# A hybrid decoder trunk: every norm's inverse root as exp(-0.5 ln(.)) on ScalarE

## The chip, the cores and the metric

The kernel runs as one program on the 8 cores of one Trainium2 chip. Each core works alone on 2048 tokens of one of the two sequences; nothing is exchanged. The time is the device time of the slowest core, in microseconds (us); less is better. The engines are TensorE (PE, with its weight loads PEld), VectorE (DVE), ScalarE (ACT), GpSimd (POOL) and SyncE (SP).

## What is computed

Two layers over x (2, 8192, 1024), conditioned by a vector c. Layer 0 mixes tokens with a Conformer convolution, layer 1 with a pooling mixer; each is followed by a SwiGLU FFN of width 2816, and one RMS norm ends the stack. The reference, cut to what matters:

```python
def rms_norm(x, g):
    return x * lax.rsqrt(jnp.mean(x * x, axis=-1, keepdims=True) + EPS) * g

def layer_norm(x, g, b):
    mu = jnp.mean(x, axis=-1, keepdims=True)
    var = jnp.mean(jnp.square(x - mu), axis=-1, keepdims=True)
    return (x - mu) * lax.rsqrt(var + EPS) * g + b

for i in range(2):
    h = modulate(rms_norm(x, norm_mix_g[i]), sh_m, sc_m)
    y = conformer_conv(h, ...) if i == 0 else multiscale_pool(h, ...)   # the first has a layer_norm inside
    x = x + (1.0 + g_m) * y
    h = modulate(rms_norm(x, norm_ffn_g[i]), sh_f, sc_f)
    x = x + (1.0 + g_f) * ((silu(h @ w_gate) * (h @ w_up)) @ w_down)
return rms_norm(x, final_g)
```

## The kernel before

The channels lie on the 128 partitions in 8 chunks, the tokens along the free axis. The residual x stays on chip. The tokens of a core, with a short overlap, are cut into five token tiles of 384 to 432 columns (`TILES`, mostly 416). There are six kinds of norm, each done once per token tile, 30 in all: `a1` (before the convolution module), `a3` (the LayerNorm inside it), `f0` (before the first FFN), `pm` (before the pooling mixer), `f1` (before the second FFN) and `fin` (the last).

**The order.** `order()` writes one list of steps by hand, weaving tracks by estimated lengths. Each engine walks the same list and executes the steps that are its own, strictly in that order; semaphores join them. So a wait of an engine holds back whatever follows in its part of the list. Steps of a norm are `sq` (8 squares on ScalarE, L933), `st` (8 matmuls with a matrix of 1/1024 that sum over channels and broadcast the mean square to all partitions, L753; for the LayerNorm also the mean, L749), `rt`, `rc` and 8 scalings (`sc`, or `ln` for the LayerNorm, `y` for the last).

**A norm before.** At `rt`, ScalarE runs a one-column dummy Sqrt (L942) that draws its function table in ahead of time, then waits for `st` and computes Sqrt(mean square + eps) from PSUM into a buffer `RS` (L958), and runs a one-column dummy of SiLU or sigmoid (L960), which draws the next table in. For the LayerNorm it first copies the mean (L953), runs the dummy at L954, waits for VectorE's variance (L1109, L1111) and takes the root in place (L956). At `rt` VectorE waits for the root and computes the reciprocal of the first half of the columns (L1113); at `rc`, which may stand later in the list, that of the second half (L1119). There are two `RS` buffers, one for `a3` and `pm`, one for the other kinds. Then come the scalings on VectorE: L1133 for `f0`, `f1` and `pm`, where ScalarE then applies scale and shift (L983, and L978 for a few columns); L1145 for `a1`, which goes straight to TensorE; L1160 for `a3`, after a centring on VectorE (L1158, tiles 0 and 1) or on GpSimd (L645, tiles 2 to 4), with ScalarE's SiLU behind it (L989); L1218 for `fin`, whose result is stored.

**Around it.** TensorE's matmuls are L769 and L772 (first pointwise product), L786 (convolution), L800 (second pointwise product), L814, L825 and L840 (gate, up and down of the FFN), L854, L871 and L874 (pooling mixer: projection and pooling bands), L726 (conditioning). VectorE adds results into x (L1209) and multiplies gate and up (L1203, L1166). ScalarE does the SiLUs and sigmoids (L1015, L1009), the convolution's evictions (L1023) and the mixer's (L1039). Weights come through three slots: `wt` (layer, piece) is three DMAs of GpSimd's queue, behind a wait until the slot is free; `ada` i is one DMA of conditioning weights. GpSimd executes `ada`, `w1`, `w2`, `wt`, `pool` and the centring; the first loads stand ahead of its walk through the list.

Of the kernel before, what the change touches and what calls it, by code (L numbers as in the profile page):

```python
# [14 lines left out]
NCH = 8  # L15
# [126 lines left out]
def first_order():  # L142


    nxt = norm("a1", 1)
    out = sq("a1", 0) + [("mods", 2), ("st", "a1", 0), ("rt", "a1", 0), ("rc", "a1", 0), ("mods", 3), ("der", 0, "mix")]
    out += [("sc", "a1", 0, c) for c in range(NCH)] + EARLY
    out += sq("a1", 1) + nxt[:3] + [("mods", 0)] + nxt[3:] + [("mods", 1), ("der", 0, "sh"), ("bw", 0)]
    for t in EARLY:
        out += [("glu",) + t[1:], ("mask", t[1])]  # L150
    out += [("pw1", 0, 1), ("pw1", 1, 1), ("bw", 1), ("pw1", 2, 0), ("mask", 2)]
    nxt = norm("a1", 2)
    out += sq("a1", 2) + [("pw1", 3, 0), ("mask", 3)] + nxt[:2] + [("pw1", 2, 1)] + nxt[2:] + [("pw1", 3, 1)]
    for j in TILES[2:]:
        steps = [[("pw1", oc, j)] + BLOCKS.get((oc, j), []) for oc in range(4)]
        if j + 1 < NTL:
            nxt = sq("a1", j + 1) + norm("a1", j + 1)
            out += nxt[:8] + steps[0] + nxt[8:11] + steps[1] + nxt[11:14] + steps[2] + nxt[14:17] + steps[3] + nxt[17:]
        else:
            for oc in range(4):  # L160
                out += steps[oc] + [("cm", oc // 2, 2 * (oc % 2) + q) for q in range(2)]
    base = [(oc, j) for oc in (4, 5) for j in TILES]
    base += [(oc, j) for js in (TILES[:3], TILES[3:]) for oc in (6, 7) for j in js]
    after = {i: [] for i in range(len(base))}
    for c, at in enumerate(((1, 2), (3, 4), (5, 6), (8, 9), (10, 11), (13, 14), (16, 16), (18, 18))):
        if c in (6, 7):
            after[at[0] - 1].append(("halo", c))
        for g in range(NG):
            after[at[g // 4]].append(("conv", c, g, 0))
    for c, at in ((2, 3), (3, 5), (4, 7), (5, 10), (6, 12), (7, 15)):  # L170
        for q in range(4):
            after[at + q // 2].append(("cm", c, q))
    for at, t in HELD.items():
        after[at].append(t)
    after[8] += [("mods", 9), ("der", 0, "ffn")]
    after[15].append(("mods", 10))
    for i, t in enumerate([("xb", j, c) for j in TILES for c in range(NCH)]):
        after[8 + i // 4].append(t)
    for i, (oc, j) in enumerate(base):
        out += [("bw", oc // 2)] if j == 0 and oc % 2 == 0 else []  # L180
        out += [("pw1", oc, j)] + ([("mask", oc)] if j == 0 else []) + after[i]
        if i >= 17:
            out += sq("a3", 0)[2 * (i - 17):2 * (i - 16)]
    out += [("conv", 6, g, 1) for g in range(NG)] + sq("a3", 0)[6:] + lnorm(0)[:2]
    return out + [("conv", 7, g, 1) for g in range(NG)]


def order():

    out = first_order()  # L190
    out += [("rc", "a3", 0), ("w2", 1), ("ada", 11), ("wt", 0, 0), ("wt", 0, 1)]
    before = None
    first = [t for c in range(NCH) for t in (("ln", 0, c), ("sq", "a3", 1, c))]
    for k in range(NTL + 3):
        tracks = []
        if 2 <= k < NTL + 2:
            tracks += [(norm("f0", k - 2)[:2], AFTER, AFTER), (norm("f0", k - 2)[2:], AFTER + 0.1, AFTER + 0.5)]
        if k < NTL:
            tracks.append((lnorm(k) if k else first, 0.3 if k > 1 else 0, 0.95))
        if 1 <= k < NTL - 1:  # L200
            tracks.append((sq("a3", k + 1), 0.6, 1))
# [70 lines left out]
    j = NTL - 1  # L272
    return out + ffn_unit(None, before, "fin") + norm("fin", j)[:3] + [("y", j, c) for c in range(NCH)]


def build_nc():
# [14 lines left out]
    with contextlib.ExitStack() as st:  # L291
# [116 lines left out]
        UNIT_I = {u: i for i, u in enumerate(UNITS)}  # L408
        RING = [(L, p) for L in (0, 1) for p in range(NP)]
        RING_SLOT = [0, 1, 2, 0, 1, 2, 1, 2, 0, 1, 2, 0]  # L410

# [25 lines left out]
        act_mean = Ev(sem("act_mean"), TILES)  # L437
        act_rt = Ev(sem("act_rt"), of("rt"))
        act_tb = Ev(sem("act_tb"), TBS)
# [9 lines left out]
        dve_var = Ev(sem("dve_var"), [(j, i) for j in TILES for i in range(2)])  # L449
        dve_rs = Ev(sem("dve_rs"), of("rc"))  # L450
        dve_cen = Ev(sem("dve_cen"), [s for s in of("ln") if s[1] < 2])
# [80 lines left out]
        with nc.Block() as block:  # L532
# [53 lines left out]
            def _(e):  # L586
# [74 lines left out]
                w1(2)  # L661
                ada(4)
                ada(5)
                for s in ALL:
# [19 lines left out]
            def _(e):  # L684
                def bank_free(s):

                    i = BANKED_I[s]
                    if i >= 4:
# [11 lines left out]
                        elif t[:2] == ("st", "a3"):  # L700
                            e.wait_ge(act_mean.sem, act_mean.at[t[2]])
                        elif t[0] == "st":
                            e.wait_ge(act_rt.sem, act_rt.at[("rt",) + t[1:]])
                        else:
                            e.wait_ge(dve_x.sem, dve_x.at[t])
# [197 lines left out]
            def _(e):  # L903
# [31 lines left out]
                def root(s):  # L935
# [5 lines left out]
                    if k != "a3":  # L941
                        e.activation(DUM[:, 0, of("rt").index(s):][:, :1], EPSB, AF.Sqrt)  # L942
                    e.wait_ge(pe_stat.sem, pe_stat.at["st", k, j])
# [8 lines left out]
                    if k == "a3":  # L952
                        e.copy(MEAN[:, :n], bank_of(("st", k, j))[:, :n]).then_inc(act_mean.sem, 1)  # L953
                        e.activation(DUM[:, 1, of("rt").index(s):][:, :1], EPSB, AF.Sqrt)  # L954
                        e.wait_ge(dve_var.sem, dve_var.at[j, 1])
                        e.activation(rs[:, :n], rs[:, :n], AF.Sqrt, bias=EPSB[:, 0:1]).then_inc(act_rt.sem, 1)  # L956
                    else:
                        e.activation(rs[:, :n], bank_of(("st", k, j))[:, :n], AF.Sqrt, bias=EPSB[:, 0:1]).then_inc(act_rt.sem, 1)  # L958
                    if k != "fin" or j < NTL - 1:
# [111 lines left out]
            def _(e):  # L1071
# [30 lines left out]

                def recip(s):
                    _, k, j = s
                    n = ncols(k, j)
                    rs = rs_buf(k)
                    if k == "a3":
# [3 lines left out]
                        e.tensor_tensor(rs[:, :n], bank_of(("var", k, j))[:, :n], rs[:, :n], ALU.subtract).then_inc(dve_var.sem, 1)  # L1111
                    e.wait_ge(act_rt.sem, act_rt.at[s])
                    e.reciprocal(rs[:, :n // 2], rs[:, :n // 2])  # L1113

                def recip_rest(s):
                    _, k, j = s
                    n = ncols(k, j)
                    rs = rs_buf(k)
                    e.reciprocal(rs[:, n // 2:n], rs[:, n // 2:n]).then_inc(dve_rs.sem, 1)  # L1119

# [6 lines left out]
                def scaled(s):  # L1127
                    _, k, j, c = s
                    n = ncols(k, j)
                    if c == 0:  # L1130
                        e.wait_ge(dve_rs.sem, dve_rs.at["rc", k, j])
                    tb = tb_free(s)
                    e.tensor_tensor(cols(tb, n), xv(k, j, c), cols(rs_buf(k), n), ALU.mult).then_inc(dve_tb.sem, 1)  # L1133

                def modulated(s):
# [5 lines left out]
                    if c == 0:  # L1141
                        e.wait_ge(dve_rs.sem, dve_rs.at["rc", k, j])
                        if j == 0:
# [4 lines left out]
                def ln(s):  # L1148
                    _, j, c = s
                    n = ncols("a3", j)  # L1150
                    if c == 0:
                        e.wait_ge(dve_rs.sem, dve_rs.at["rc", "a3", j])
                    tb = TB[TBS_I[s] % 2]
# [58 lines left out]
                def final(s):  # L1212
                    _, j, c = s
                    n = ncols("fin", j)
                    if c == 0:
                        e.wait_ge(dve_rs.sem, dve_rs.at["rc", "fin", j])
                    e.wait_ge(act_sq.sem, act_sq.at["sq", "fin", j, c])
# [9 lines left out]
                for s in ALL:  # L1227
# [6 lines left out]
                    elif s[0] == "rt":  # L1234
                        recip(s)
                    elif s[0] == "rc":
                        recip_rest(s)
                    elif s[0] == "sc":
# [189 lines left out]
```

## Time and profile before

| | us |
|---|---|
| three runs | 1416.55, 1422.00, 1429.78 |
| median | 1422.0 |
| the profiled execution | 1415.6 |
| its span on the slowest core (core 1), first to last instruction | 1413.8 |
| spans of the eight cores | 1404.5 to 1413.8 |
| mean granted TensorE clock of the cores | 0.960 to 0.967 |

The profile is of one execution. Busy time is the time in which an engine had an instruction of its own running. A wait is put down to the instruction that released it. A "stage" below is a stretch of that execution's span. The clock column is the share of full clock that TensorE was granted, between 0.5 (1.2 GHz) and 1 (2.4 GHz).

### The profile page before, as it was taken

How to read it: one execution, taken by the hardware profiler on the slowest of the kernel's cores; microseconds unless marked ns; L12 is line 12 of the kernel's file. 1: busy time of each engine (PE TensorE's matmuls, PEld its weight loads, DVE VectorE, ACT ScalarE, POOL GpSimd, SP SyncE). 2: the span in 40 equal slices, each digit the busy share in tenths (PEclk: the TensorE clock that was granted, in tenths of full speed). 3: DMA queues.
4: the chain of work that ended last, by engine and by line, in shares of the span. 5: the costliest groups of instructions: out<-in, count | busy, mean ns of one | idle time of the engine just before them, and what ended most of it. 6: DMA issues, size and time to landing. Idle time of an engine off the chain costs nothing.

```text
span 1413.8 us, 23868 instructions; the slowest of 8 cores (1404.5 to 1413.8 us)
## 1 busy us (share of the span) xinstructions
PE 1294.0 (92%) x8312; PEld 724.7 (51%) x8312; DVE 767.0 (54%) x1231; ACT 537.6 (38%) x985; POOL 68.3 (5%) x101
## 2 busy tenths in 40 slices
PE   2699987679999999999999978889999999999996
PEld 1346654235555555555555544555555555555552
DVE  2356643656666644444444566678444444445767
ACT  2452577776544311111112677886111111113343
POOL 1000000021020000000000000000000000000000
PEclk9889998779999999999999999999999999999998
DMA  9995773860002307569330031135050402200222
GB/s 201 243 150 85 131 127 61 144 117 1 1 1 32 58 1 123 91 93 140 78 58 1 1 55 36 24 69 88 3 90 1 68 1 29 39 1 1 51 92 97
DMA packets 51025, 94.86 MB, mean 67 GB/s; under 512 B 20448, under 2 KB 42080, under 8 KB 42976
## 3 DMA queue, kind: packets, MB, share of 16 engines
q0 software_dynamic: 17680, 74.51, 30.7%
q1 hardware_dynamic: 33232, 18.83, 5.6%
q8 instruction: 72, 1.18, 0.3%
q14 instruction: 41, 0.34, 0.1%
HBM read 144.11 MB, written 8.39 MB: 108 GB/s over the span
## 4 chain that ended last, share of the span: by engine, by line
PE 77%; ACT 6%; DVE 5%; DMA 5%; issue 4%; SPq 1%; POOL 1%; DVEq 0%; ACTq 0%; POOLq 0%
PE ps L825 21%; PE ps L814 20%; PE ps L840 19%; DMA sb<-adaw 4%; PE ps L772 3%; PE ps L769 3%; PE ps L800 3%; PE ps L786 2%; PE ps L753 2%; ACT sb L933 1%; DVE sb L1209 1%; ACT sb L983 1%; PE ps L854 1%; PE ps L726 1%; SPq L549 1%
## 5 line engine op out<-in xcount | busy, mean ns | idle before, releaser
L1209 DVE SCALAR_TENSOR_TENSOR sb<-ps,sb 128x416 f32<-128x416 f32 (+2 forms) x560 | 347.4, 638 | 35.6 <-PE ps L800 10.4
L814 PE MATMUL ps<-sb 128*128 128x416 bf16 (+2 forms) x1760 | 355.0, 343 | 4.3 <-ACT sb L983 3.9
L825 PE MATMUL ps<-sb 128*128 128x416 bf16 (+2 forms) x1760 | 352.1, 341 | 0.0
L840 PE MATMUL ps<-sb 128*128 128x416 bf16 (+2 forms) x1760 | 346.6, 336 | 5.2 <-DVE sb L1209 3.3
L1203 DVE TENSOR_TENSOR sb<-ps,sb 128x416 bf16<-128x416 f32 (+2 forms) x220 | 128.5, 584 | 401.8 <-PE ps L825 367.4
L1015 ACT ACTIVATE sb<-ps 128x416 f32<-128x416 f32 (+2 forms) x220 | 112.0, 510 | 565.6 <-PE ps L814 561.8
L814 PEld LDWEIGHTS ps<-sb 128*128 128x128 bf16 x1760 | 169.7, 97 | 147.9 <-issue 10.5
L825 PEld LDWEIGHTS ps<-sb 128*128 128x128 bf16 x1760 | 168.5, 96 | 143.6 <-issue 2.3
L840 PEld LDWEIGHTS ps<-sb 128*128 128x128 bf16 x1760 | 168.5, 97 | 139.3 <-issue 9.7
L933 ACT ACTIVATE sb<-sb 128x416 bf16<-128x416 f32 (+5 forms) x240 | 120.9, 537 | 98.9 <-DVE sb L1209 42.5
L983 ACT ACTIVATE sb<-sb 128x416 bf16<-128x416 f32 (+2 forms) x120 | 85.9, 730 | 49.7 <-DVE sb L1133 49.5
L800 PE MATMUL ps<-sb 128*128 128x416 bf16 (+1 forms) x320 | 68.5, 362 | 11.8 <-ACT sb L989 7.8
L769 PE MATMUL ps<-sb 128*128 128x416 bf16 (+1 forms) x320 | 68.8, 354 | 11.4 <-DMA sb<-w 5.4
L1113 DVE RECIPROCAL sb<-sb 128x208 f32<-128x208 f32 (+3 forms) x30 | 43.3, 1443 | 57.1 <-ACT sb L958 52.5
L1133 DVE TENSOR_TENSOR sb<-sb 128x416 f32<-128x416 f32 (+2 forms) x120 | 68.5, 583 | 5.9 <-ACT sb L983 4.8
L772 PE MATMUL ps<-sb 128*128 128x416 bf16 (+1 forms) x320 | 66.9, 354 | 0.0
L1166 DVE SCALAR_TENSOR_TENSOR sb<-ps,sb 128x416 bf16<-128x416 f32 (+1 forms) x40 | 26.0, 651 | 74.4 <-ACT sb L1009 74.4
L1009 ACT ACTIVATE sb<-ps,sb 128x416 f32<-128x416 f32 (+1 forms) x40 | 24.2, 608 | 79.5 <-PE ps L772 65.3
L800 PEld LDWEIGHTS ps<-sb 128*128 128x128 bf16 x320 | 31.8, 100 | 44.0 <-issue 20.9
L786 PE MATMUL ps<-sb 128*128 128x258 bf16 (+2 forms) x400 | 42.1, 265 | 11.4 <-DVE sb L1182 6.7
L753 PE MATMUL ps<-sb 128*128 128x416 bf16 (+3 forms) x240 | 51.9, 362 | 0.6 <-ACT sb L933 0.4
L769 PEld LDWEIGHTS ps<-sb 128*128 128x128 bf16 x320 | 31.1, 100 | 37.7 <-issue 17.6
(68 smaller groups left out, 747.8 us busy)
## 6 DMA issues: line engine op xcount, KB each, us to landing
sb<-adaw POOLq DMA_DIRECT2D x24, 1024.0 KB, 10.9
sb<-wg POOLq DMA_DIRECT2D x8, 1024.0 KB, 10.4
sb<-wu POOLq DMA_DIRECT2D x8, 1024.0 KB, 16.8
sb<-wd POOLq DMA_DIRECT2D x8, 1024.0 KB, 21.2
sb<-x POOLq DMA_DIRECT2D x4, 1664.0 KB, 57.4
sb<-w POOLq DMA_DIRECT2D x6, 1024.0 KB, 19.5
y<-sb SPq DMA_DIRECT2D x3, 1664.0 KB, 5.6
sb<-sb SPq DMA_DIRECT2D x48, 65.5 KB, 3.1
```

Of the source, the lines that this page charges most:

```text
L753: m = e.matmul(bank[:, :n], ONESD, sq_buf(k, j)[:, c, :n], start=c == 0, stop=c == NCH - 1)
L769: e.matmul(pa[:, :n], w[:, kc, jj * 128:(jj + 1) * 128], HA[:, kc, a:a + n], start=kc == 0, stop=kc == NCH - 1)
L772: m = e.matmul(pg[:, :n], w[:, kc, 256 + jj * 128:256 + (jj + 1) * 128], HA[:, kc, a:a + n], start=kc == 0, stop=kc == NCH - 1)
L800: m = e.matmul(cols(bank_of(s), n), W2[:, kc, do * 128:(do + 1) * 128], uv("f0", j, kc), start=kc == 0, stop=kc == NCH - 1)
L814: m = e.matmul(cols(pair_banks(s)[0], n), ring[slot_of(L, p)][0][:, kc, fi * 128:(fi + 1) * 128], uv(k, j, kc), start=kc == 0, stop=kc == ...
L825: m = e.matmul(cols(pair_banks(s)[1], n), ring[slot_of(L, p)][1][:, kc, fi * 128:(fi + 1) * 128], uv(k, j, kc), start=kc == 0, stop=kc == ...
L840: m = e.matmul(bank_of(s)[:, :n], ring[slot_of(L, p)][2][:, fi, do * 128:(do + 1) * 128], z[:, fi, :n], start=fi == 0, stop=fi == nf - 1)
L933: e.activation(cols(sq_buf(k, j)[:, c], n), src, AF.Square).then_inc(act_sq.sem, 1)
L983: e.activation(dst, src, AF.Identity, bias=sh[:, c:c + 1], scale=gm[:, c:c + 1]).then_inc(act_tb.sem, 1)
L1015: e.activation(sg[:, :n], pair_banks(s)[0][:, :n], AF.Silu).then_inc(act_sg.sem, 1)
L1203: e.tensor_tensor(z[:, fi, :n], pair_banks(s)[1][:, :n], SG[PAIR_I[g] % 2][:, :n], ALU.mult).then_inc(dve_z.sem, 1)
L1209: e.scalar_tensor_tensor(xv(k, j, c), cols(bank_of(s), n), gate, xv(k, j, c), ALU.mult, ALU.add).then_inc(dve_x.sem, 1)
```

## The change

ScalarE computes ln(v + eps) into `RS` where it computed the root, waits for its own result and computes exp(-0.5 times that) in place. Both reciprocal halves on VectorE and the step `rc` are gone; VectorE's, and with it the scalings', wait is now for ScalarE's second result. VectorE's part of `rt` is only the LayerNorm's variance. The PSUM bank of the sum is released by the Ln, as by the Sqrt before. The dummies ahead are Ln instead of Sqrt; the dummy behind stands after the Exp. Besides, a function `behind` takes `rc` out of the finished list and moves a weight load behind the step that frees its slot where it stood ahead of it; the load of piece (0, 1) and the conditioning blocks 4 and 5 change their places; the dummies' buffer is carved earlier. The diff, cut to its core:

```diff
+def behind(steps):
+    out = [s for s in steps if s[0] != "rc"]
+    for t, freed in WEIGHTS_BEHIND:
+        i = out.index(t)
+        if i < out.index(freed):
+            out.remove(t)
+            out.insert(out.index(freed) + 1, t)
+    return out
...
+RING = [(L, p) for L in (0, 1) for p in range(NP)]
+RING_SLOT = [0, 1, 2, 0, 1, 2, 1, 2, 0, 1, 2, 0]
+WEIGHTS_BEHIND = [(("wt",) + RING[r], ("mix", NTL - 1, NCH - 1) if r == 8 else
+                   ("dn",) + RING[max(i for i in range(r) if RING_SLOT[i] == RING_SLOT[r])] + (NTL - 1, NCH - 1))
+                  for r in range(3, len(RING))] + [(("wt", 0, 2), ("pw2", NTL - 1, NCH - 1))]
...
-    out += sq("a1", 1) + nxt[:3] + [("mods", 0)] + nxt[3:] + [("mods", 1), ("der", 0, "sh"), ("bw", 0)]
+    out += sq("a1", 1) + nxt[:3] + [("mods", 0)] + nxt[3:] + [("mods", 1), ("ada", 4), ("ada", 5), ("der", 0, "sh"), ("bw", 0)]
...
-    out += [("rc", "a3", 0), ("w2", 1), ("ada", 11), ("wt", 0, 0), ("wt", 0, 1)]
+    out += [("rc", "a3", 0), ("w2", 1), ("ada", 11), ("wt", 0, 0)]
...
         if k == 2:
+            tracks.append(([("wt", 0, 1)], 0.3, 0.3))
...
+        DUM = view(carve(3 * 30 * 4), [3, 30], F32)
...
-                ada(4)
-                ada(5)
...
                     if k != "a3":
-                        e.activation(DUM[:, 0, of("rt").index(s):][:, :1], EPSB, AF.Sqrt)
+                        e.activation(DUM[:, 0, of("rt").index(s):][:, :1], EPSB, AF.Ln)
...
-                        e.activation(DUM[:, 1, of("rt").index(s):][:, :1], EPSB, AF.Sqrt)
+                        e.activation(DUM[:, 1, of("rt").index(s):][:, :1], EPSB, AF.Ln)
                         e.wait_ge(dve_var.sem, dve_var.at[j, 1])
-                        e.activation(rs[:, :n], rs[:, :n], AF.Sqrt, bias=EPSB[:, 0:1]).then_inc(act_rt.sem, 1)
+                        e.activation(rs[:, :n], rs[:, :n], AF.Ln, bias=EPSB[:, 0:1]).then_inc(act_ms.sem, 1)
                     else:
-                        e.activation(rs[:, :n], bank_of(("st", k, j))[:, :n], AF.Sqrt, bias=EPSB[:, 0:1]).then_inc(act_rt.sem, 1)
+                        e.activation(rs[:, :n], bank_of(("st", k, j))[:, :n], AF.Ln, bias=EPSB[:, 0:1]).then_inc(act_ms.sem, 1)
+                    e.wait_ge(act_ms.sem, act_ms.at[s])
+                    e.activation(rs[:, :n], rs[:, :n], AF.Exp, scale=-0.5).then_inc(act_rs.sem, 1)
...
-                    e.wait_ge(act_rt.sem, act_rt.at[s])
-                    e.reciprocal(rs[:, :n // 2], rs[:, :n // 2])
-
-                def recip_rest(s):
-                    _, k, j = s
-                    n = ncols(k, j)
-                    rs = rs_buf(k)
-                    e.reciprocal(rs[:, n // 2:n], rs[:, n // 2:n]).then_inc(dve_rs.sem, 1)
...
-                        e.wait_ge(dve_rs.sem, dve_rs.at["rc", k, j])
+                        e.wait_ge(act_rs.sem, act_rs.at["rt", k, j])
```

The last pair stands at the first scaling of every kind of norm.

## Rows read from the trace of the kernel before

**Rows 1.** The page's part 1: the span, and busy time by engine.

```profile
span 1413.8 us, 23868 instructions; the slowest of 8 cores (1404.5 to 1413.8 us)
...
PE 1294.0 (92%) x8312; PEld 724.7 (51%) x8312; DVE 767.0 (54%) x1231; ACT 537.6 (38%) x985; POOL 68.3 (5%) x101
```

**Rows 2.** Stages: length, busy us of PE, PEld, DVE, ACT, POOL, clock, DMA share, GB/s.

```profile
50.00:120.00 70.00, 63.54 (x475) 33.99 (x476) 36.09 (x62) 31.14 (x57) 2.66 (x5) 0.87 0.85 178
230.00:262.00 32.00, 19.38 (x112) 10.13 (x110) 13.58 (x22) 21.22 (x44) 2.65 (x5) 0.63 0.69 108
262.00:320.00 58.00, 42.05 (x204) 19.33 (x203) 37.79 (x61) 39.77 (x70) 11.42 (x12) 0.80 0.69 119
320.00:770.00 450.00, 447.46 (x2841) 245.62 (x2840) 230.54 (x386) 117.11 (x210) 31.68 (x41) 1.00 0.32 53
770.00:960.00 190.00, 164.65 (x1128) 97.79 (x1126) 127.09 (x206) 142.76 (x255) 3.18 (x6) 0.94 0.20 34
...
1350.00:1414.00 64.00, 49.82 (x273) 25.60 (x270) 46.42 (x74) 23.36 (x41) 0.00 (x0) 0.93 0.20 81
```

**Rows 3.** Groups by line, ScalarE: count | busy us, mean ns | idle us before.

```profile
L933 ACT ACTIVATE sb<-sb 128x416 bf16<-128x416 f32 (+5 forms) x240 | 120.9, 537 | 98.9 <-DVE sb L1209 42.5 <-PE ps L753 32.7 <-DMA sb<-x 20.1
...
L960 ACT ACT_TABLE_LOAD x29 | 37.2, 1283 | 0.5
...
L942 ACT ACT_TABLE_LOAD x25 | 32.1, 1283 | 0.4
...
L958 ACT ACTIVATE sb<-ps,sb 128x416 f32<-128x416 f32 (+3 forms) x25 | 14.9, 596 | 16.0 <-PE ps L753 16.0
...
L956 ACT ACTIVATE sb<-sb 128x416 f32<-128x416 f32 (+1 forms) x5 | 3.2, 639 | 0.0
```

**Rows 4.** Groups by line on VectorE.

```profile
L1113 DVE RECIPROCAL sb<-sb 128x208 f32<-128x208 f32 (+3 forms) x30 | 43.3, 1443 | 57.1 <-ACT sb L958 52.5 <-ACT sb L956 4.5
L1119 DVE RECIPROCAL sb<-sb 128x208 f32<-128x208 f32 (+3 forms) x30 | 42.5, 1418 | 0.0
```

**Rows 5.** Waits, whole span: waiter <- releaser: us in total, times, longest.

```profile
PE ps L854 <- ACT sb L983: 19.3, 16, 5.0
```

**Rows 6.** Timeline of the tail: start us, length us, instruction [idle before it].

```profile
1401.86 1.28 ACT L942 ACT_TABLE_LOAD   x1
...
1403.26 0.59 ACT L958 ACTIVATE sb<-ps,sb 128x416 f32<-128x416 f32 x1
1403.95 1.45 DVE L1113 RECIPROCAL sb<-sb 128x208 f32<-128x208 f32 x1 [2.76 <-ACT sb L958]
...
1406.89 4.59 DVE L1218 SCALAR_TENSOR_TENSOR sb<-sb 128x416 f32<-128x416 f32 x8 [0.17 <-DVE sb L1119]
```

**Rows 7.** The same tail, earlier: TensorE's wait for the last product.

```profile
1394.64 0.86 PE L840 MATMUL ps<-sb 128*128 128x416 bf16 x4 [1.31 <-DVE sb L1203]
```

**Rows 8.** ScalarE's waits for VectorE, stretch 818 to 846 us.

```profile
ACT sb L983 <- DVE sb L1133: 5.7, 8, 2.6
```

**Rows 9.** The same, stretch 862 to 896 us.

```profile
ACT sb L983 <- DVE sb L1133: 4.2, 4, 2.3
```

**Rows 10.** The same, stretch 262 to 283 us.

```profile
ACT sb L989 <- DVE sb L1160: 4.7, 4, 2.8
```

**Rows 11.** The same, stretch 896 to 960 us.

```profile
ACT sb L983 <- DVE sb L1133: 5.6, 11, 1.6
```

**Rows 12.** The same, stretch 283 to 320 us.

```profile
ACT sb L989 <- DVE sb L1160: 3.7, 6, 1.0
ACT sb L983 <- DVE sb L1133: 3.0, 3, 2.2
```

**Rows 13.** VectorE's wait for GpSimd, stretch 283 to 320 us.

```profile
DVE sb L1160 <- POOL sb L645: 7.6, 8, 1.5
```

**Rows 14.** Timeline, first LayerNorm: ScalarE stays busy.

```profile
243.29 2.81 ACT L1023 ACTIVATE sb<-ps,sb 128x104 bf16<-128x104 f32 x8
```

**Rows 15.** Timeline, 75 to 78 us: TensorE waits for the third token tile's rows.

```profile
76.64 0.34 PE L769 MATMUL ps<-sb 128*128 128x416 bf16 x1 [1.44 <-DVE sb L1145]
```

More of the change, by code:

```diff
@@ L272, in order @@
     j = NTL - 1
-    return out + ffn_unit(None, before, "fin") + norm("fin", j)[:3] + [("y", j, c) for c in range(NCH)]
+    return behind(out + ffn_unit(None, before, "fin") + norm("fin", j)[:3] + [("y", j, c) for c in range(NCH)])
 def build_nc():
@@ L408, in build_nc @@
         UNIT_I = {u: i for i, u in enumerate(UNITS)}
-        RING = [(L, p) for L in (0, 1) for p in range(NP)]
-        RING_SLOT = [0, 1, 2, 0, 1, 2, 1, 2, 0, 1, 2, 0]
         def sem(name):
@@ L437, in build_nc @@
         act_mean = Ev(sem("act_mean"), TILES)
-        act_rt = Ev(sem("act_rt"), of("rt"))
+        act_ms = Ev(sem("act_ms"), of("rt"))
         act_tb = Ev(sem("act_tb"), TBS)
@@ L449, in build_nc @@
         dve_var = Ev(sem("dve_var"), [(j, i) for j in TILES for i in range(2)])
-        dve_rs = Ev(sem("dve_rs"), of("rc"))
+        act_rs = Ev(sem("act_rs"), of("rt"))
         dve_cen = Ev(sem("dve_cen"), [s for s in of("ln") if s[1] < 2])
@@ L702, in bank_free @@
                         elif t[0] == "st":
-                            e.wait_ge(act_rt.sem, act_rt.at[("rt",) + t[1:]])
+                            e.wait_ge(act_ms.sem, act_ms.at[("rt",) + t[1:]])
                         else:
@@ L1101, in bias, with variance @@
                     e.tensor_tensor(B1E[:, 4 * b:4 * b + 4], bank_of(s)[:, 0:4], pv("b1", 4 * b, 4), ALU.add).then_inc(dve_b1.sem, 1)
-                def recip(s):
+                def variance(s):
                     _, k, j = s
@@ L1141, in modulated @@
                     if c == 0:
-                        e.wait_ge(dve_rs.sem, dve_rs.at["rc", k, j])
+                        e.wait_ge(act_rs.sem, act_rs.at["rt", k, j])
                         if j == 0:
@@ L1151, in ln @@
                     if c == 0:
-                        e.wait_ge(dve_rs.sem, dve_rs.at["rc", "a3", j])
+                        e.wait_ge(act_rs.sem, act_rs.at["rt", "a3", j])
                     tb = TB[TBS_I[s] % 2]
@@ L1215, in final @@
                     if c == 0:
-                        e.wait_ge(dve_rs.sem, dve_rs.at["rc", "fin", j])
+                        e.wait_ge(act_rs.sem, act_rs.at["rt", "fin", j])
                     e.wait_ge(act_sq.sem, act_sq.at["sq", "fin", j, c])
@@ L1234, in _ @@
                     elif s[0] == "rt":
-                        recip(s)
-                    elif s[0] == "rc":
-                        recip_rest(s)
+                        variance(s)
                     elif s[0] == "sc":
```

1 line of the change is left out of this document (removed).

## The prediction

> **What bounds the kernel now.** I read the page first. TensorE is busy 1294.0 of 1413.8 us, VectorE 767.0, ScalarE 537.6 [rows 1], so at most about 120 us can come from filling TensorE's idle time, and only where it is idle. The busy time by stage shows where that is [rows 2]. From 320 to 770 us TensorE is busy 447.5 of 450 us at full clock: nothing done to a norm there can shorten it, and 960 to 1350 looks the same. The idle time lies in four places that hold norms: the first norms (50 to 120: 6.5 us idle), the LayerNorms and first FFN norms (230 to 262: 12.6; 262 to 320: 16.0), the pooling mixer (770 to 960: 25.4), and the end (1350 to 1414: 14.2). The rest of the idle time, ahead of 50 us and in the convolution from 120 to 230, meets no norm that sets it.
>
> The groups by line then give the prices. Every norm makes its inverse root as a Sqrt on ScalarE (0.60 us from PSUM, 0.64 from SBUF) between two table loads of 1.28 us [rows 3], and then two reciprocals of half a tile on VectorE, 1.44 and 1.42 us, 30 of each; VectorE stood idle 57.1 us ahead of the first halves, waiting for the root [rows 4]. The waits tell who suffers: in the mixer TensorE waits 19.3 us in total for ScalarE's scaled rows [rows 5]. ScalarE in turn waits there for VectorE [rows 8, 9, 11]. Last, the timeline of the tail shows the chain in the open [rows 6].
>
> **What is removed.** 60 reciprocals, 85.8 us of VectorE [rows 4], and VectorE's early wait: it used to stop at the root's place in its program; now it stops only at the first scaling, so residual updates and products in between run ahead. The latter is worth at most the 57.1 us of idle [rows 4], most of it under a busy TensorE.
>
> **What is added.** 30 Exp instructions on ScalarE, each behind a wait for its own Ln. The trace has none. By the nearest rows an SBUF-to-SBUF instruction of that size is 0.54 us (squares, the low end) to 0.64 us (Sqrt with a bias pointer, the high end) [rows 3]; Exp has no written bias, so I take 0.56. The wait for one's own result is shown only on VectorE, 0.17 us [rows 6]; on ScalarE I take 0.09, between nothing and that. So 0.65 us a norm, bounds 0.54 and 0.81: 19.5 us of ScalarE in all. Ln in place of Sqrt costs nothing, bounds plus and minus 0.05 us (the spread of the two Sqrt forms). The chain of one norm shrinks from root 0.60, hand-over 0.10, halves 1.44 and 1.42, hand-over 0.17, together 3.63 us from the root's start to the first scaling (1403.26 to 1406.89 [rows 6]; the halves overlap a little), to 0.60 + 0.65 + 0.10 = 1.35: 2.28 less. But ScalarE's return load of 1.28 us used to run under the reciprocals and now runs after Exp. Where ScalarE itself does the next step, it is ready 0.65 us later than before, and only the part of its wait for VectorE that is longer than that is won.
>
> **Table loads.** Before there are two a norm: 25 ahead of the Sqrt of the RMS norms, five at the LayerNorms, 29 back [rows 3]. I take it that one load serves Ln and Exp, so the count stays. A third load would cost at least 1.28 us, and 1.40 by the tail, where the Sqrt starts 1.40 us behind the load's start [rows 6]; nothing in the trace excludes it, so it is a rival below. The Trainium skill, "ScalarE: Activation LUTs", section "Table sets: the hidden batching unit", lists one set with both exp and ln; by it the count stays, and no run here shows it yet. The same page ("What ACT_TABLE_LOAD costs") puts a switch at about 2.66 us with a drain; the tail's 1.40 us from load to root does not agree, and I go by the row.
>
> **What is moved.** Weight loads and two conditioning blocks change place in the step list. Only GpSimd's queue executes them. Conditioning blocks 4 and 5 (one DMA each) were the last of its opening and are now the first of its list, with the same waits. Load (0, 1), three DMAs, moves behind steps of other engines only; GpSimd's next own step, the first centring of LayerNorm tile 2, follows it before and after. The nine loads of later ring turns already stood behind the step that frees their slot, so the new function leaves them where they are. The scratch buffer moves by address. All of this I cost at nothing: the queue's own order is what hides it, and if it did change, a late load (0, 1) would show as a new wait of TensorE for weights.
>
> **The sum, place by place**, against the profiled execution, in saved time. For a stretch I take ScalarE's waits for VectorE, subtract 0.65 for each norm in it, and count three quarters, since the two engines still hand each piece back and forth:
> - 818 to 846: 5.7 [rows 8] less 1.3 is 4.4; 3.3.
> - 862 to 896: 4.2 [rows 9] less 1.3 is 2.9; 2.2.
> - 896 to 960, four norms: 5.6 [rows 11] less 2.6 is 3.0; 2.2.
> - First mixer norm, near 785: its second half of 1.42 stands right ahead of the scaling [rows 4]; 1.4.
> - 262 to 283: 4.7 [rows 10] less 0.65 is 4.05; 3.0.
> - 283 to 320, two norms: 3.7 and 3.0 [rows 12] less 1.3 is 5.4, but VectorE waits 7.6 for GpSimd's centring there [rows 13], a pace that stays; I take under half, 2.4.
> - First LayerNorm: ScalarE has eight convolution evictions (2.81 us) right behind the root [rows 14] and never waits for VectorE; Exp pushes them: minus 0.65.
> - Third first-mixer tile, at 76 us: TensorE waits 1.44 [rows 15]; the half goes, but ScalarE's sigmoid ahead comes 0.65 later: 0.8.
> - The end: 2.28 of the chain [rows 6], and TensorE's 1.31 wait for a product that stood behind a norm's second half [rows 7]: 3.6.
> These make 18.3 us. TensorE's granted clock was 0.80 in 262 to 320 and 0.94 in the mixer [rows 2], under full where it idled; shorter gaps may give some back, bounds nothing and about 6 (20% of 42 us busy is 8, 6% of 165 us busy is 10, and a third of these 18); I take 1.7. Sum 20 us saved.
>
> The profiled execution took 1415.6 us (span 1413.8 and 1.8 around it); the median of the runs shown is 1422.0, lowest 1416.6. Lowest less 20 is 1397, median less 20 is 1402: I say **1400**, own range 1391 to 1408.
>
> **Rivals.**
> - **ScalarE's pace holds (0.22).** The gaps in the mixer and the LayerNorm stage stay, as ScalarE was busy 142.8 of 190 us in the mixer, more than VectorE's 127.1 [rows 2]. For it: those totals. Against: its waits of 4.2 to 5.7 us for VectorE in each stretch. Then the end gives 3.6 and the rest a third of 14.7, 4.9: about 1413.
> - **A third table load (0.10).** 1.40 more for each norm on ScalarE. With 2.05 for a norm in place of 0.65 the same places give 1.2, 0, minus 2.6 (5.6 less 8.2), 2.0, 1.2 and minus 2.05, nothing near 76 and 785 us, and 2.2 at the end (0.88 and 1.31): 2 saved, about 1420. With a switch of 2.66 us, as the page named above has it, those 13 norms would each add 1.26 more; that estimate is 14 lost, 1436.
> - **ScalarE becomes the bound (0.06), slower.** Exp sits in ScalarE's queue ahead of squares, SiLUs and evictions; if every one of the 20 norms from LayerNorm to second FFN pushes TensorE by 0.65, that is 13 lost, less 2.28 at the end: about 1433; with the high price, 0.81, 1436. It decides where ScalarE's wait for VectorE is under 0.65 a norm; measured, it is 1.4 to 4.7 a norm outside the first LayerNorm [rows 8 to 12, 14].
> - **More clock comes back (0.04):** the 6 us bound instead of 1.7, and the full waits instead of three quarters: 29 saved, about 1391 or less.
>
> **How the numbers follow.** The forecast has 0.58. A measurement of this kernel tells about 1% from no change, 14 us: below 1408 is faster, above 1436 slower. Faster: nearly all of the forecast and the last rival, and a little of the first, 0.64. Same: the rest of the first, the third load, most of the bound: 0.32. Slower: the upper ends of the last two dear cases, 0.04. The range of 8 in 10 is 1388 to 1417: from the last rival to the first with some spread, leaving out the two dear ones and the ends.
>
> **What would show it.** Right: no reciprocal on VectorE, busy near 681; Ln then Exp with no load between, 0.55 to 0.6 each; ScalarE busy near 555; the tail's first scaling 1.35 us behind Ln's start; TensorE's wait for scaled rows down from 19.3 to about 9; GpSimd's order unchanged. Wrong: a load between Ln and Exp; TensorE's idle time in the mixer still about 25 us; a SiLU on which TensorE newly waits; more than 0.17 us between Ln's end and Exp's start.

## The result, and the profile after

The changed kernel takes 1399.9 us (median of five runs), the kernel before 1416.6 (median of five, two more than were shown above). The ratio is 0.9885, 95% interval 0.9864 to 0.9906: about 16 us or 1.15% faster. In some executions one die is granted a lower clock and the time is longer; every ratio in this document leaves those out. The forecast said 1400 us, but it subtracted 20 us from a start between 1416.6 and 1422.0; of the time itself 16 came.

The page of the changed kernel's profiled execution, for [rows 1], and its busy time by stage, for [rows 2] (same columns):

```profile
span 1396.8 us, 23838 instructions; the slowest of 8 cores (1391.8 to 1396.8 us)
...
PE 1286.6 (92%) x8312; PEld 724.2 (52%) x8312; DVE 689.2 (49%) x1171; ACT 552.2 (40%) x1015; POOL 68.8 (5%) x101
```

```profile
50.00:120.00 70.00, 61.37 (x484) 33.73 (x481) 29.11 (x57) 33.02 (x60) 2.66 (x5) 0.92 0.87 183
230.00:262.00 32.00, 20.06 (x101) 10.06 (x99) 12.28 (x23) 22.58 (x45) 2.65 (x5) 0.63 0.75 119
262.00:320.00 58.00, 42.62 (x229) 20.89 (x227) 28.75 (x53) 39.20 (x71) 11.43 (x12) 0.85 0.64 113
320.00:770.00 450.00, 447.88 (x2845) 246.09 (x2843) 217.26 (x377) 123.91 (x222) 32.21 (x41) 1.00 0.32 53
770.00:960.00 190.00, 169.12 (x1216) 102.82 (x1214) 113.23 (x204) 154.32 (x277) 4.78 (x9) 0.96 0.21 36
1350.00:1397.00 47.00, 36.03 (x195) 18.14 (x193) 30.41 (x54) 18.14 (x33) 0.00 (x0) 0.91 0.27 110
```

VectorE is 77.8 us less busy (689.2 against 767.0), ScalarE 14.6 more (552.2 against 537.6). TensorE's work is the same. The prediction expected VectorE near 681: it subtracted the reciprocals' 85.8 us in full, but instructions that follow one another on VectorE overlap a little in the trace, and some 6 us of the 85.8 were such overlap. 320 to 770 us is as full as before: nothing was won there. The groups by line on ScalarE, for [rows 3]; L971 and L969 are now the Ln, L973 the Exp, L975, L955 and L967 the table loads of the dummies:

```profile
L975 ACT ACT_TABLE_LOAD x29 | 37.2, 1283 | 0.5
...
L955 ACT ACT_TABLE_LOAD x25 | 32.1, 1283 | 0.4
...
L973 ACT ACTIVATE sb<-sb 128x416 f32<-128x416 f32 (+3 forms) x30 | 16.4, 547 | 3.0 <-ACT sb L971 0.4
L971 ACT ACTIVATE sb<-ps,sb 128x416 f32<-128x416 f32 (+3 forms) x25 | 14.9, 596 | 17.1 <-PE ps L766 17.1
L967 ACT ACT_TABLE_LOAD x5 | 6.4, 1283 | 0.1
...
L969 ACT ACTIVATE sb<-sb 128x416 f32<-128x416 f32 (+1 forms) x5 | 3.2, 640 | 0.0
```

Exp takes 0.547 us, and there are 29, 25 and 5 loads as before: none between Ln and Exp. The waits, for [rows 5] and for ScalarE's waits for VectorE (L998 is L983 of before, L1142 L1133, L867 L854). First the group of L983 in the kernel before, with its wait for VectorE at the end, then the changed kernel:

```profile
L983 ACT ACTIVATE sb<-sb 128x416 bf16<-128x416 f32 (+2 forms) x120 | 85.9, 730 | 49.7 <-DVE sb L1133 49.5
```

```profile
ACT sb L998 <- DVE sb L1142: 29.0, 50, 2.5
...
PE ps L867 <- ACT sb L998: 16.4, 16, 2.5
```

ScalarE waited 49.5 us for VectorE's scaled tiles (LayerNorms apart) before and waits 29.0 now; TensorE's wait for ScalarE's rows went from 19.3 to only 16.4. The timeline of the tail, for [rows 6], and the stretch ahead of it, for [rows 7]:

```profile
1386.76 1.28 ACT L955 ACT_TABLE_LOAD   x1
...
1388.16 0.59 ACT L971 ACTIVATE sb<-ps,sb 128x416 f32<-128x416 f32 x1
1389.12 0.55 ACT L973 ACTIVATE sb<-sb 128x416 f32<-128x416 f32 x1 [0.37 <-ACT sb L971]
1389.84 4.59 DVE L1227 SCALAR_TENSOR_TENSOR sb<-sb 128x416 f32<-128x416 f32 x8 [3.75 <-ACT sb L973]
```

```profile
1377.96 2.43 PE L853 MATMUL ps<-sb 128*128 128x416 bf16 x12
1378.80 0.58 DVE L1212 TENSOR_TENSOR sb<-ps,sb 128x416 bf16<-128x416 f32 x1
...
1380.65 0.69 PE L853 MATMUL ps<-sb 128*128 128x416 bf16 x3 [0.26 <-DVE sb L1218]
```

The first scaling (L1227) starts 1.68 us behind the Ln's start; it was 3.63. Exp started 0.37 us behind the end of Ln here. VectorE's product (L1212) now comes while TensorE is at work, and the wait of 1.31 us ahead of the last down products is gone.

**By place.** TensorE issues the same 8312 matmuls in the same order in every kernel of this study. So the start of the matmul with a given number can be compared: below is by how much it came earlier than in the kernel before (us), taken as the difference of two medians over the eight cores of the profiled executions. The kernel before stands with its own times in the second line.

```
matmul number (of 8312)      1530   2160   4680   4920   5100   5400   5880   8100    end
kernel before, at           234.5  379.8  770.4  807.2  845.7  898.9  965.0 1355.5 1408.7
changed kernel, earlier by    1.3    4.4    4.2    5.4    8.1   10.5   11.0   11.0   14.1
```

So 1.3 us stand ahead of the LayerNorms, 3.1 in the LayerNorm stage (1530 to 2160), nothing under the FFN, 6.8 in the mixer (4680 to 5880), and 3.1 at the end. The slowest cores of the two executions differ by 17.0 us, the medians by 14.1, and the timed runs by 16. How well a place is known shows in the spread of the eight cores within one execution. The end took 53.2 to 53.5 us before and 50.0 to 50.2 after, the mixer 193.5 to 197.8 and 186.9 to 188.6, the LayerNorm stage 143.8 to 148.0 and 141.7 to 142.9: these three gains are clear of it. Matmul 1530 starts anywhere from 228.8 to 237.0 us before and from 230.9 to 235.4 after, so the 1.3 us ahead of the LayerNorms are not shown to be a gain.

### The profile page after: what moved, and what is told of

It is laid out like the page before. It is cut to its first block, busy times and chain, and to the rows that moved or that the text cites. A ratio compares the mean times of both kernels' runs of the same rounds, so it can differ in the third digit from the quotient of the medians.

```text
span 1396.8 us, 23838 instructions; the slowest of 8 cores (1391.8 to 1396.8 us)
## 1 busy us (share of the span) xinstructions
PE 1286.6 (92%) x8312; PEld 724.2 (52%) x8312; DVE 689.2 (49%) x1171; ACT 552.2 (40%) x1015; POOL 68.8 (5%) x101
## 4 chain that ended last, share of the span: by engine, by line
PE 75%; DMA 9%; ACT 5%; SPq 4%; issue 3%; DVE 2%; POOL 1%; DVEq 0%; ACTq 0%; POOLq 0%
PE ps L838 21%; PE ps L827 21%; PE ps L853 20%; DMA sb<-adaw 6%; DMA sb<-sb 3%; PE ps L813 3%; SPq L564 2%; PE ps L766 2%; SPq L573 2%; PE ps L785 2%; PE ps L782 2%; PE ps L799 1%; ACT sb L998 1%; PE ps L867 1%; PE ps L739 1%
## 5 line engine op out<-in xcount | busy, mean ns | idle before, releaser
L1212 DVE TENSOR_TENSOR sb<-ps,sb 128x416 bf16<-128x416 f32 (+2 forms) x220 | 128.9, 586 | 447.3 <-PE ps L838 384.6
L998 ACT ACTIVATE sb<-sb 128x416 bf16<-128x416 f32 (+2 forms) x120 | 85.6, 729 | 29.2 <-DVE sb L1142 29.0
L1142 DVE TENSOR_TENSOR sb<-sb 128x416 f32<-128x416 f32 (+2 forms) x120 | 68.4, 580 | 13.3 <-ACT sb L998 8.3
L739 PE MATMUL ps<-sb 128*128 128x1 bf16 x768 | 22.8, 163 | 30.7 <-DMA sb<-adaw 30.1
```

Source lines behind the costliest of these rows:

```text
L998: e.activation(dst, src, AF.Identity, bias=sh[:, c:c + 1], scale=gm[:, c:c + 1]).then_inc(act_tb.sem, 1)
L1212: e.tensor_tensor(z[:, fi, :n], pair_banks(s)[1][:, :n], SG[PAIR_I[g] % 2][:, :n], ALU.mult).then_inc(dve_z.sem, 1)
```

## The experiments

All ratios are against the kernel before, with 95% intervals. The table gives what each kernel won in three places, by the same reckoning. Each row is one execution, the medians of its eight cores.

```
                              LayerNorm stage   mixer   end
changed kernel                      3.1          6.8    3.1
e1 step list of before              2.8          7.0    3.1
e2 halves at rc                    -0.4         -5.1   -0.5
e3 idle reciprocals back           -0.2          2.1    3.2
e4 second Exp                       2.5          2.5    3.4
e5 evictions on VectorE             3.0          6.3    3.4
e7 e5 and last table early          3.1          6.1    4.2
e8 no Exp                           6.2         11.0    4.1
e9 mixer norms as before            2.6          0.8    3.4
e10 no load between a pair          4.6         13.5    3.3
e11 e10 and last table early        5.0         13.9    4.1
e12 kernel before, no such load     0.5          5.7   -0.2
```

**The moved loads (e1).** The changed kernel with the step list of before:

```diff
-    out += ... [("mods", 1), ("ada", 4), ("ada", 5), ("der", 0, "sh"), ("bw", 0)]
+    out += ... [("mods", 1), ("der", 0, "sh"), ("bw", 0)]
-    out += [("rc", "a3", 0), ("w2", 1), ("ada", 11), ("wt", 0, 0)]
+    out += [("rc", "a3", 0), ("w2", 1), ("ada", 11), ("wt", 0, 0), ("wt", 0, 1)]
-    for t, freed in WEIGHTS_BEHIND: ...
+                ada(4)
+                ada(5)
```

> The changed kernel with the step list of the kernel before (weight load (0,1), conditioning blocks 4 and 5 and the nine ring loads at their old places; the function behind only drops rc). Theory: GpSimd's own order is the same, so nothing moves: 1400 us, within 3 us of the changed kernel's 1399.9, saving about 16 us against the kernel before. Rival, that the moved loads are a part of the gain: 1405 or more, with TensorE's waits for weights or conditioning above 35 us in the first 320 us.

Measured: 1402.4 us, ratio 0.9894 (0.9873 to 0.9915), beside 0.9885 of the changed kernel. The instructions of GpSimd's queue stand in the same order in both. The moved steps are worth nothing that can be measured; the gain is the arithmetic's.

**VectorE's early stop (e2).** The kernel before, with both reciprocal halves at `rc`:

```diff
-                    e.wait_ge(act_rt.sem, act_rt.at[s])          # at rt
-                    e.reciprocal(rs[:, :n // 2], rs[:, :n // 2])
+                    e.wait_ge(act_rt.sem, act_rt.at[("rt", k, j)])   # at rc
+                    e.reciprocal(rs[:, :n // 2], rs[:, :n // 2])
                     e.reciprocal(rs[:, n // 2:n], rs[:, n // 2:n]).then_inc(dve_rs.sem, 1)
```

> The kernel before, but VectorE takes both reciprocal halves at rc, so it no longer stops at rt to wait for the root. Theory, that the gain is the removed 2.9 us of VectorE and the shorter chain: this gives nothing or costs a little, since the first half now also stands right ahead of the scaling where rt and rc are apart (f0, f1, pm, a1 from the third token tile on): 1415 to 1420 us. Rival, that VectorE's early stop was the main loss (57.1 us idle ahead of the first halves): half of the 16 us or more comes back, 1408 us or less.

Measured: 1423.4 us, ratio 1.0053 (1.0033 to 1.0073), slower by some 7 us, more than either view had. Taking the early stop away did not pay: whatever it gave, the 1.44 us a norm that moved to the place right ahead of the scaling cost more, 5.1 us net in the mixer alone. So the 57.1 us of idle time [rows 4] were not the main loss. What the early stop was worth by itself this run does not show, as it changes both at once.

**VectorE's time or the chain (e3).** The changed kernel with two reciprocals a norm put back on VectorE, which nobody waits for:

```diff
+                        e.reciprocal(SCR[:, :n], PVS[:, :n]).then_inc(dve_fill, 1)   # at rt and at rc, n half a tile
```

> The changed kernel with VectorE's two reciprocals per norm put back as work that nobody waits for (of a constant, into a scratch buffer of bf16), at the places of rt and rc. It has the short chain and the Exp but VectorE's 86 us back. Theory, that VectorE's own time was what held the norms where it is dense and the chain only at the very end: 1409 to 1413 us, the end's 2.3 us kept. Rival, that the latency of the chain root, halves, scaling is the gain: 1400 to 1404 us.

Measured: 1411.5 us, ratio 0.9959 (0.9943 to 0.9975). The group of them on VectorE:

```profile
L1141 DVE RECIPROCAL sb<-sb 128x208 bf16<-128x208 f32 (+3 forms) x60 | 86.2, 1436 | 1.2
```

It came out in the theory's range. With VectorE's 86 us back, two thirds of the gain go: all of the LayerNorm stage's and 4.7 of the mixer's 6.8. The end keeps its 3.2, since VectorE idles there while ScalarE works: there it is the chain alone. Elsewhere most of it is VectorE's own time ahead of the scalings. The 2.1 us that stay in the mixer, although Exp is there, come from what e3 leaves as changed: the shorter chain and the missing early stop. No run separates these two.

**What ScalarE's added time costs (e4, e8).** A second Exp behind each, and no Exp at all. In e8 the scalings take the logarithm itself.

```diff
+                    e.wait_ge(act_rs.sem, act_rs.at[s])                     # e4
+                    e.activation(SCR, rs[:, :352], AF.Exp, scale=-0.5)
...
-                    e.wait_ge(act_ms.sem, act_ms.at[s])                     # e8
-                    e.activation(rs[:, :n], rs[:, :n], AF.Exp, scale=-0.5).then_inc(act_rs.sem, 1)
```

> The changed kernel with a second Exp of 352 columns behind each (into a scratch buffer, after a wait for the first), about 0.57 us more of ScalarE per norm, 17 us in all. Theory, that ScalarE's time counts in the mixer, above all from 896 us on, and in the LayerNorm stage, and nowhere else: 13 norms by 0.57, half of it hidden: 1403 to 1406 us, and the mixer's part of it 2 to 3 us. Rival, ScalarE has room everywhere: 1400. Rival, ScalarE is the bound at every norm of the dense stages: 20 by 0.57, 1411 or more.

> The changed kernel with the 30 Exps and their waits left out: the scalings take the logarithm itself, so the norms' values are not the reference's. It tells what the Exp costs on the path. Theory, from the second Exp's 6 to 7 us of 17: about 6 to 8 us saved against the changed kernel, 0.65 of it at the very end and about 4 in the mixer, 1392 to 1394. Rival, that the first Exp is hidden where the second was not: 1398 to 1400.

Measured: e4 1406.9 us, ratio 0.9926 (0.9910 to 0.9942); e8 1393.6, ratio 0.9852 (0.9814 to 0.9890). The second Exp of e4 on ScalarE:

```profile
L976 ACT ACTIVATE sb<-sb 128x352 bf16<-128x352 f32 x30 | 14.9, 497 | 2.7
```

Both ways agree. A second Exp costs 4.3 us in the mixer (6.8 to 2.5), the first one's absence brings 4.2 there, over ten norms: about 0.4 us of TensorE's time for 0.6 of ScalarE's. The theory's place was right, its size for e4 (2 to 3 us in the mixer, 1403 to 1406) too small. In e8 the median met the forecast of 1392 to 1394, and the cores' mixer times (183.3 to 184.3 us) lie clear of the changed kernel's. Of the first Exp's 30 times 0.65, about 19 us of ScalarE, some 5 to 9 us stand on the path: the ratios of e8 and the changed kernel give 5, though their intervals overlap, the traces 8.7 (22.8 less 14.1).

**By place, on the chip (e9).** The ten norms `pm` and `f1` as before, the other twenty as changed:

```diff
+        OLD = ("pm", "f1")
-                        e.activation(rs[:, :n], bank..., AF.Ln, bias=EPSB[:, 0:1]).then_inc(act_ms.sem, 1)
+                        e.activation(rs[:, :n], bank..., AF.Sqrt if k in OLD else AF.Ln, ...).then_inc(act_ms.sem, 1)
+                    # for OLD: no Exp, and VectorE's two halves at rt and rc
```

> The changed kernel with the ten norms pm and f1 as before (Sqrt and reciprocal halves at rt and rc), the other twenty as changed. Theory, by place: the mixer's part of the gain, 6.8 us in the traces (forecast 9.1), is lost and nothing else: 1406 to 1408. Rival, that the places depend on one another or that the mixer's gain was noise between executions: within 3 us of 1400.

Measured: 1407.0 us, ratio 0.9944 (0.9924 to 0.9965), and 0.8 us won in the mixer in place of 6.8. The other places keep theirs (2.6 for 3.1, 3.4 for 3.1). The places add up, and the table can be read by place.

**ScalarE's load in the mixer (e5).** The theory after e4 was that ScalarE, busy 154.3 of 190 us, had become the bound there, above all from 896 us on. The evictions of the mixer's projection go to VectorE:

```diff
-                    e.copy(buf[:rows, h * 512:(h + 1) * 512], bank_of(s)[:rows, :]).then_inc(act_q.sem, 1)      # ScalarE
+                    e.tensor_copy(buf[:rows, h * 512:(h + 1) * 512], bank_of(s)[:rows, :]).then_inc(act_q.sem, 1)   # VectorE
```

> The changed kernel with the 42 evictions of the pooling mixer's projection (0.58 us each, 24 us, 154 of 190 us of ScalarE busy there) moved from ScalarE to VectorE (113 busy). Theory, that after the change ScalarE is what holds the mixer, above all from 896 us on: 4 to 8 us saved against the changed kernel, 1392 to 1396. Rival, that the mixer is held by the hand-overs of the scalings between the two engines whatever their load: 1400, within 2 us.

Measured: 1400.5 us, ratio 0.9885 (0.9867 to 0.9904): the same as without. The mixer's stage of e5, then TensorE's wait for ScalarE's rows from 775 to 960 us in e5 and in the changed kernel:

```profile
770.00:960.00 190.00, 169.78 (x1207) 102.51 (x1206) 137.48 (x245) 132.02 (x234) 4.78 (x9) 0.96 0.18 35
```

```profile
PE ps L867 <- ACT sb L998: 16.1, 16, 2.5
```

```profile
PE ps L867 <- ACT sb L998: 16.4, 16, 2.5
```

ScalarE is relieved (132.0 in place of 154.3), and TensorE waits as long. The forecast of 1392 to 1396 fell. By itself this does not clear ScalarE's load, as the work went to VectorE (137.5 busy for 113.2), whose time counts by e3, and ScalarE's waits for VectorE's scaled tiles rose from 7.8 to 13.4 us between 775 and 960. The traces say more, at two pairs of norms that stand together. At the first, ScalarE took in e5 the same 7.17 us from the first Ln to the first scaled rows (L998) as in the changed kernel (below), for no eviction stood in between:

```profile
811.33 0.61 ACT L971 ACTIVATE sb<-ps,sb 128x416 f32<-128x416 f32 x1 [1.41 <-PE ps L766]
...
818.50 1.29 ACT L998 ACTIVATE sb<-sb 128x384 bf16<-128x384 f32 x2
```

At the last pair TensorE waits in the changed kernel (first fence) 1.42 us for an eviction that ScalarE (L1054) makes behind its table loads. In e5 (second fence) VectorE makes the eviction (L1217), but behind a product (L1212, now L1202) for which it waits 2.99 us, as ScalarE's SiLU stands behind the same loads:

```profile
915.13 0.61 PE L867 MATMUL ps<-sb 128*104 128x256 bf16 x4 [1.42 <-ACT sb L1054]
```

```profile
915.47 0.59 DVE L1202 TENSOR_TENSOR sb<-ps,sb 128x416 bf16<-128x416 f32 x1 [2.99 <-ACT sb L1030]
...
916.92 0.21 PE L884 MATMUL ps<-sb 104*128 104x104 bf16 x1 [1.69 <-DVE sb L1217]
```

So the next theory: what counts of ScalarE is not its load as a whole but the stretch from the sum to the first thing that another engine waits for, with the Exps and the table loads in it.

**ScalarE's stretch from the sum to the first scaled rows (e10, e12).** This is ScalarE in the changed kernel at the first pair of norms of the mixer, `pm` of tile 1 and `f1` of tile 0:

```profile
810.96 0.61 ACT L971 ACTIVATE sb<-ps,sb 128x416 f32<-128x416 f32 x1 [1.41 <-PE ps L766]
811.66 0.55 ACT L973 ACTIVATE sb<-sb 128x416 f32<-128x416 f32 x1
812.23 1.28 ACT L975 ACT_TABLE_LOAD   x1
...
813.73 1.28 ACT L955 ACT_TABLE_LOAD   x1
...
815.13 0.56 ACT L971 ACTIVATE sb<-ps,sb 128x384 f32<-128x384 f32 x1
815.79 0.52 ACT L973 ACTIVATE sb<-sb 128x384 f32<-128x384 f32 x1
816.33 1.28 ACT L975 ACT_TABLE_LOAD   x1
...
817.73 0.50 ACT L1030 ACTIVATE sb<-ps 128x416 f32<-128x416 f32 x1
818.13 1.29 ACT L998 ACTIVATE sb<-sb 128x384 bf16<-128x384 f32 x2
```

The Exp of the first norm ends at 812.2. Then SiLU's table comes in (812.23), and with nothing in between that needs it the table of Ln again (813.73). Only at 818.1 does ScalarE come to the first scaled rows. e10 leaves out those dummies where no SiLU or sigmoid stands between two norms:

```diff
+                TABLED = [t for t in ALL if table(t)]      # the steps of ScalarE that need a table, in order
+                    loaded = at > 0 and table(TABLED[at - 1]) == "Ln"
-                    if k != "a3":
+                    if k != "a3" and not loaded:
                         e.activation(DUM[:, 0, ...], EPSB, AF.Ln)
-                    if k != "fin" or j < NTL - 1:
+                    if at + 1 < len(TABLED) and table(TABLED[at + 1]) != "Ln":
```

e12 is the kernel before with the same edit (Sqrt in place of Ln).

> The changed kernel without the dummies between two norms that have no SiLU or sigmoid between them on ScalarE (the first two norms, three pairs of f0 and a3, three pairs of pm and f1): the pair keeps the table of Ln and Exp, so two loads and two dummies, 2.97 us of ScalarE, go ahead of the first scaled rows. Theory, that it is ScalarE's stretch from the sum to the first scaled rows that counts in the mixer (and not ScalarE's load as a whole): 5 to 8 us saved against the changed kernel, 1392 to 1395, most of it in the mixer. Rival, that the scalings' hand-overs alone hold it: 1398 to 1400.

> The kernel before with the same dummies and loads left out. There VectorE waits for the second root of a pair in front of its scalings, so the 2.97 us should count as well: theory, 4 to 8 us saved against the kernel before, 1409 to 1413. Rival, that before the change the loads lay hidden under the reciprocals: 1415 to 1417.

Measured: e10 1392.6 us, ratio 0.9834 (0.9809 to 0.9859), some 7 us under the changed kernel, its interval below that one's, and within the forecast. The expectation counts seven pairs, but the trace has 50 table loads for 60, so five pairs lost theirs: the first two norms, one of `f0` and `a3`, and three of `pm` and `f1` in the mixer. The same pair in e10:

```profile
815.00 0.61 ACT L980 ACTIVATE sb<-ps,sb 128x416 f32<-128x416 f32 x1 [1.41 <-PE ps L766]
815.70 0.55 ACT L982 ACTIVATE sb<-sb 128x416 f32<-128x416 f32 x1
816.30 0.58 ACT L980 ACTIVATE sb<-ps,sb 128x384 f32<-128x384 f32 x1
816.98 0.52 ACT L982 ACTIVATE sb<-sb 128x384 f32<-128x384 f32 x1
817.52 1.28 ACT L984 ACT_TABLE_LOAD   x1
...
818.92 0.50 ACT L1039 ACTIVATE sb<-ps 128x416 f32<-128x416 f32 x1
819.32 1.29 ACT L1007 ACTIVATE sb<-sb 128x384 bf16<-128x384 f32 x2
```

From the first Ln to the first scaled rows (L1007) it is 4.32 us (815.00 to 819.32), and was 7.17 (810.96 to 818.13): 2.85 less, where 2.97 was expected. The mixer wins 13.5 us in place of 6.8, with three pairs of loads gone, and TensorE's wait for the rows falls:

```profile
PE ps L867 <- ACT sb L1007: 12.2, 14, 2.1
```

e12: ratio 0.9961 (0.9942 to 0.9979), some 5.5 us under the kernel before, 5.7 of it in the mixer by the traces; by the ratio that is about 1411, within the forecast of 1409 to 1413. So the loads counted before the change as well; they were not hidden by the reciprocals.

**The last table (e7, e11).** The dummy Ln of the very last norm goes ahead of its squares, in e7 on top of e5 and in e11 on top of e10:

```diff
+                        if (k, j) == ("fin", NTL - 1):      # in the squares, at the first chunk
+                            e.activation(DUM[:, 0, ...], EPSB, AF.Ln)
```

> As e5, and the dummy Ln of the very last norm stands ahead of its squares (ScalarE idles there for VectorE) in place of behind them, so the table load is done when the sum is. Theory: the tail's Ln starts when the sum is there, 0.9 us earlier; 1391 to 1395. Rival, that Square does not run in the same set and loads of its own come back: 1 to 4 us more than e5.

> As e10, and the table of the last Ln is loaded ahead of its squares. Theory: 0.8 us less at the end than e10, as the last Ln then starts 0.1 us behind the sum: 1391 to 1394. Rival: no difference, if the sum is what is late.

Measured: e7 1401.2 us, ratio 0.9890 (0.9871 to 0.9909); e11 1392.2, ratio 0.9822 (0.9795 to 0.9848). The tail of e7 on ScalarE (squares, Ln, Exp):

```profile
1384.64 4.46 ACT L948 ACTIVATE sb<-sb 128x416 bf16<-128x416 f32 x8 [3.48 <-DVE sb L1210]
1389.74 0.61 ACT L973 ACTIVATE sb<-ps,sb 128x416 f32<-128x416 f32 x1 [0.63 <-PE ps L766]
1390.44 0.55 ACT L975 ACTIVATE sb<-sb 128x416 f32<-128x416 f32 x1
```

The last Ln now waits for the sum and not for the table. The end wins 4.2 and 4.1 us in place of 3.4 and 3.3: 0.8 each, for 0.9 and 0.8 forecast, too little for the timed runs to show. The time forecast for e7, 1391 to 1395, rested on e5's theory and fell with it. The squares run under the table of Ln and Exp with no load of their own. e11 is the best of the study, 1.8% under the kernel before.

## Why the prediction was right, and where it was not

- **What bounds it.** Right: 320 to 770 us stayed full, and the gain lies in the places named; for the first of the four, ahead of the LayerNorms, it is not shown.
- **Removed.** Right as to VectorE's time: e3 shows that this is what counted outside the end. The early stop, to which at most 57.1 us were given and none counted, was not the main loss (e2); what it was worth by itself stays open.
- **Added.** Exp took 0.547 us (0.56 forecast). The wait behind Ln was 3.0 us for 30 in the group of L973, 0.1 each (0.09 forecast), but 0.37 at the very end, above the 0.17 that was taken as the upper bound and named as a sign of being wrong.
- **Table loads.** Right: 59 for the norms before and after, none between. By "Table sets: the hidden batching unit" of the Trainium skill ("ScalarE: Activation LUTs") one set holds both functions, and the trace agrees. The same page of the Trainium skill, section "What ACT_TABLE_LOAD costs", puts a switch at about 2.66 us with a drain. These traces show otherwise: 1.28 us for the load, and the next instruction starts 0.01 us later.
- **Moved.** Right: nothing (e1).
- **The sum, place by place** (forecast, then measured from the table of matmuls): ahead of the LayerNorms 0.8 and 1.3 (within the cores' spread); LayerNorm stage 4.75 (3.0, 2.4 and minus 0.65) and 3.1; first mixer norm 1.4 and 1.2; 818 to 846 3.3 and 2.7; 862 to 896 2.2 and 2.4; **896 to 960 2.2 and 0.5**; the end 3.6 and 3.1; clock 1.7 and nothing that can be told apart. Together 20 and 14.1 in the traces, 16 in the timed runs.
- **The step that failed** is the rule for a stretch: ScalarE's wait for VectorE less 0.65 a norm, times three quarters. It took any wait of ScalarE for VectorE as time to be won, even where ScalarE had come late to its first rows and the waits lay behind them. From 896 us on, the pair of norms stood with four table loads. Between matmuls 5400 and 5880 the changed kernel won 0.5. Without Exp (e8) it is 1.8, so three quarters of the 5.6 us of waits, 4.2, were too much at this place, and Exp took 1.3 of the 1.8. With the loads of the pairs gone (e10) it is 3.0. So there ScalarE's stretch behind the sums held TensorE as well. VectorE's time counted too: with the reciprocals back (e3) the place took 1.1 us longer than in the kernel before.
- **The first LayerNorm.** From its Ln to its first scaled rows it took 5.39 us, for 4.84 with the Sqrt (its conv evictions 2.81 us in both [rows 14]): 0.55 of ScalarE's time lost, 0.65 forecast; what of it reached TensorE no run separates. ScalarE there, in the kernel before (Sqrt, first rows) and in the changed kernel (Ln, Exp, evictions, first rows):

```profile
241.25 0.63 ACT L956 ACTIVATE sb<-sb 128x400 f32<-128x400 f32 x1
...
246.09 0.72 ACT L989 ACTIVATE sb<-sb 128x400 bf16<-128x400 f32 x1
```

```profile
238.62 0.63 ACT L969 ACTIVATE sb<-sb 128x400 f32<-128x400 f32 x1
239.35 0.54 ACT L973 ACTIVATE sb<-sb 128x400 f32<-128x400 f32 x1
...
241.30 2.81 ACT L1038 ACTIVATE sb<-ps,sb 128x104 bf16<-128x104 f32 x8
244.01 0.71 ACT L1004 ACTIVATE sb<-sb 128x400 bf16<-128x400 f32 x1
```

- **The end.** The wait for the product went, as forecast; the chain shrank by 1.95 us in place of 2.28, most of it for the 0.37 above, the rest for a hand-over to VectorE of 0.17 us where 0.10 was taken.
- **Clock.** 0.85 for 0.80 in 262 to 320, 0.96 for 0.94 in the mixer [rows 2]. It rose, but what it gave back cannot be told from the shorter waits. The sum without it, 18.3, is already more than came.
- **The rivals.** No third load. ScalarE did not make the kernel slower, though Exp cost some of the gain (e4, e8). The pace rival was partly right: TensorE's wait for rows fell to 16.4, and not to about 9, and its idle time in the mixer from 25.4 to 20.9 us. The last rival's 29 us saved come to 28 by its own terms (20, 4.3 more of clock, 3.6 for full waits).

That 1400 was met to the microsecond owes something to chance: 1420 less 20 was forecast, and 1416.6 less 16.7 came, so start and saving were both some 3.4 us too high.

## What to carry to other kernels

An inverse root as exp(-0.5 ln(v)) moves 2.9 us a norm off VectorE for 0.65 us on ScalarE and no further table load; it pays where VectorE's work stands ahead of a matmul that waits, and nothing under a full TensorE. Price it by place: what counts on ScalarE is the stretch from the sum to the first rows that a matmul needs, table loads included, more than that engine's busy share. Look for two norms with nothing in between that needs the other table: leaving out such pairs of loads, five here, brought nearly half as much again as the change itself.

## What the runs showed of the hardware

- A wait of ScalarE for its own previous result cost 0.1 us on average and 0.37 in the tail of the changed kernel (0.09 in that of e7); what makes the difference stays open.
- A table load takes 1.28 us, and the next instruction starts at once (0.01 us); Square brought no load of its own, under SiLU's table or that of Ln and Exp.
- The eviction of 104 by 512 from PSUM took 0.68 us on VectorE (e5) for 0.58 on ScalarE.
- Reciprocals on VectorE took 1.44 us for 208 columns whether they wrote float32 or bf16 (e3), where a product of twice the columns takes 0.58.
